# Whole-tensor preloads of the first expert, w2 in interleaved rows, and the hidden tile transposed by TensorE

## What was changed

- Expert 0's weights are loaded whole, not in halves: w1 before the third merge unit, w3 before the sixth and w2 before the eighth (`second_merge` + 2, + 5, + 7). The wait for `o_done` 28 moves from the first output unit to the sixth merge unit.
- w2 is laid out `(c p)` and not `(p c)`: partition p holds rows p, p + 128, p + 256 and p + 384, four runs of 4 KB, where it held four neighbouring rows, one run of 16 KB.
- The hidden tile is written in plain order, transposed as a whole by TensorE into bank 6 and copied out by VectorE.

```diff
-                   w2.rearrange("e (p c) n -> p e c n", c=4))
+                   w2.rearrange("e (c p) n -> p e c n", p=P))
...
-        def half_load(which, half):
-
-            n = (KC, KC, 4)[which] // 2
-            part = slice(n * half, n * half + n)
-            landing = (first_half, landed_w[1])[half][which]
-            sp.dma_start(odd_w[which][:, part, :], sources[which][:, 0, part, :]).then_inc(landing, 16)
-
         for u in range(S2 + 3 * (NF - 2), U):
             if u == second_merge + 2:
                 sp.wait_ge(o_done, 20)
-                half_load(0, 0)
-            elif u == second_merge + 3:
-                half_load(0, 1)
-            elif u >= out20:
-                if u == out20:
+                expert_load(0, odd_w, 0, landed_w[1][0])
+            elif u in (second_merge + 5, second_merge + 7):
+                if u == second_merge + 5:
                     sp.wait_ge(o_done, 28)
-                which, half = divmod(u - out20, 2)
-                half_load(1 + which, half)
+                which = (u - second_merge - 3) // 2
+                expert_load(0, odd_w, which, landed_w[1][which])
             load(u)
...
-                    if not looped and e == 0:
-                        pe.wait_ge(first_half[n], 16)
                     pe.wait_ge(landing[n], arrived)
...
-                if not looped and e == 0:
-                    pe.wait_ge(first_half[2], 16)
+                pe.wait_ge(e_hid, done + 1)
+                nc.tensor.transpose(ps[:, 6, 0:P], hid[:, :], ident).then_inc(e_T, 1)
                 pe.wait_ge(landing[2], arrived)
                 pe.wait_ge(e_hidT, done + 1)
...
-                v.tensor_tensor(hid[:, :].rearrange("p (b i) -> p i b", b=4),
-                                silu_e[:, :].rearrange("p (i b) -> p i b", b=4),
-                                ps[:, 4 + e % 2, P:2 * P].rearrange("p (i b) -> p i b", b=4), ALU.mult)\
-                    .then_inc(e_hid, 1)
-                dve.wait_ge(e_hid, done)
-                v.transpose(hid_T[:, :], hid[:, :]).then_inc(e_hidT, 1)
+                v.tensor_tensor(hid[:, :], silu_e[:, :], ps[:, 4 + e % 2, P:2 * P], ALU.mult).then_inc(e_hid, 1)
+                dve.wait_ge(e_T, done)
+                v.tensor_copy(hid_T[:, :], ps[:, 6, 0:P]).then_inc(e_hidT, 1)
```

More of the change, by code:

```diff
@@ L454, in layers_kernel @@
     landed_w = [[sem(f"{parity}_w{n}") for n in (1, 3, 2)] for parity in ("even", "odd")]
-    first_half = [sem(f"first_half_w{n}") for n in (1, 3, 2)]
     in_third3 = [sem(f"third_w{n}_in") for n in (1, 3, 2)]
@@ L461, in layers_kernel @@
     e_w1 = sem("e_w1")
-    e_up, e_silu, e_hid, e_hidT, e_y, e_yA, e_yD = (sem(n) for n in (
-        "e_up", "e_silu", "e_hid", "e_hidT", "e_y", "e_y_act", "e_y_dve"))
+    e_up, e_silu, e_hid, e_T, e_hidT, e_y, e_yA, e_yD = (sem(n) for n in (
+        "e_up", "e_silu", "e_hid", "e_T", "e_hidT", "e_y", "e_y_act", "e_y_dve"))
     comb_done, comb_added = sem("comb_done"), [sem("comb_added0"), sem("comb_added1")]
```

## The computation

```python
mixed = sigmoid(ga) * (o_a @ w_proj_a) + sigmoid(gb) * (o_b @ w_proj_b)   # "merge" units
x = x + mixed @ w_out                                                     # "out2" units
h = rms_norm(x, g_ffn)
# group and expert of each token from h @ w_group and h @ w_expert, top 2 of one group
for e in range(32):                                  # D_MODEL 1024, EXPERT_FF 512
    hid = silu(xb @ w1[e]) * (xb @ w3[e])            # w1, w3: 1024 x 512
    y = hid @ w2[e]                                  # w2: 512 x 1024
x = x + gate * y summed over the two experts of each token
```

## Baseline

| | before |
|---|---|
| time, median of 3 | 1149.3 us |
| profiled execution, own time | 1149.9 us |
| its span | 1148.1 us |
| TensorE matmul busy | 949.9 us (83%) |
| VectorE busy | 528.4 us (46%) |
| ScalarE busy | 359.9 us (31%) |
| read from HBM | 308.14 MB |
| DMA queue of SyncE | 304.66 MB, 69.6% of 16 engines' span |
| granted TensorE clock, mean | 0.938 |

### One profiled run, no edit

One profiled execution on the slowest core, in us unless ns is written; L12 is line 12 of the kernel. 1 busy time (PEld: TensorE's weight loads), 2 busy tenths in 40 slices (PEclk: granted clock), 3 DMA queues, 4 the chain that ended last, 5 costly groups with the idle time before them and its releaser, 6 DMA issues.

```text
span 1148.1 us, 23491 instructions
## 1 busy us (share of the span) xinstructions
PE 949.9 (83%) x10355; PEld 839.9 (73%) x10355; DVE 528.4 (46%) x859; ACT 359.9 (31%) x541; POOL 46.3 (4%) x43
## 2 busy tenths in 40 slices
PE   5999999889999997999999877757675767576654
PEld 5999998889999996899988866645454545454542
DVE  4545766756655656778876641212121212121212
ACT  4444555454333335343656421010100010001011
POOL 0100001300000000000110200000000000000000
PEclk9999999899999999999999979998889698889897
DMA  9754423646555553445434977999999999999993
GB/s 333 228 184 138 152 69 111 230 135 214 183 180 186 183 176 119 154 144 181 148 132 158 346 318 288 404 428 427 428 429 429 428 429 429 428 429 429 429 427 140
DMA packets 109521, 310.02 MB, mean 270 GB/s; under 512 B 5685, under 2 KB 92409, under 8 KB 96665
## 3 DMA queue, kind: packets, MB, share of 16 engines
q1 hardware_dynamic: 107712, 304.66, 69.6%
q0 software_dynamic: 1008, 4.20, 1.0%
q10 hardware_dynamic: 744, 0.35, 0.1%
HBM read 308.14 MB, written 1.05 MB: 269 GB/s over the span
## 4 chain that ended last, share of the span: by engine, by line
PE 53%; issue 41%; DVE 3%; ACT 1%; POOL 1%; DMA 0%; ACTq 0%; POOLq 0%; DVEq 0%
PE ps L682 16%; PE ps L683 16%; PE ps L684 16%; PE ps L937 1%; DVE w_lo L1334 1%; PE ps L848 1%; PE ps L836 0%; PE ps L780 0%; DMA rows<-in_g_mix 0%; PE ps L826 0%; PE ps L815 0%; PE ps L814 0%; DVE h L1424 0%; POOL stat L628 0%; ACT junk L1194 0%
## 5 line engine op out<-in xcount | busy, mean ns | idle before, releaser
L682 PE MATMUL ps<-x_hi,w_hi 128*128 128x256 f32 x928 | 266.6, 287 | 0.0
L683 PE MATMUL ps<-x_lo,w_hi 128*128 128x256 f32 x928 | 262.7, 283 | 0.0
L684 PE MATMUL ps<-x_hi,w_lo 128*128 128x256 f32 x928 | 262.7, 283 | 0.0
L1334 DVE TENSOR_TENSOR w_lo<-arena,w_hi 128x2048 fp32r<-128x2048 f32 (+3 forms) x83 | 166.3, 2006 | 53.5 <-ACT w_hi L1076 53.0
L1011 PE MATMUL ps<-arena,xg 128*32 128x128 f32 x3968 | 133.4, 295 | 59.4 <-DMA arena<-in_w 52.3
L682 PEld LDWEIGHTS ps<-x_hi,w_hi 128*128 128x128 f32 x928 | 177.2, 191 | 5.4 <-issue 4.3
L683 PEld LDWEIGHTS ps<-x_lo,w_hi 128*128 128x128 f32 x928 | 177.3, 191 | 1.6 <-issue 1.0
L684 PEld LDWEIGHTS ps<-x_hi,w_lo 128*128 128x128 f32 x928 | 177.2, 191 | 0.2
L1011 PEld LDWEIGHTS ps<-arena,xg 128*32 128x32 f32 x3968 | 120.1, 119 | 76.0 <-DMA arena<-in_w 63.6
L1076 ACT ACTIVATE w_hi<-arena 128x2048 fp32r<-128x2048 f32 (+3 forms) x83 | 138.4, 1670 | 37.7 <-PE ps L684 27.9
L1021 PE MATMUL ps<-arena,hid_T 128*32 128x256 f32 x992 | 72.0, 439 | 55.4 <-DMA arena<-in_w 35.7
(11 more groups left out here) (272 smaller groups left out, 1291.9 us busy)
## 6 DMA issues: line engine op xcount, KB each, us to landing
arena<-in_w SPq DMA_DIRECT2D x90, 2048.0 KB, 23.3
arena<-in_w_in SPq DMA_DIRECT2D x43, 1024.0 KB, 5.3
arena<-in_w_ffn_in SPq DMA_DIRECT2D x22, 1024.0 KB, 5.1
arena<-in_w_ffn_out SPq DMA_DIRECT2D x11, 1024.0 KB, 4.9
arena<-in_w_out SPq DMA_DIRECT2D x8, 1024.0 KB, 6.1
arena<-in_w SPq DMA_DIRECT2D x6, 1024.0 KB, 9.3
third_w<-in_w SPq DMA_DIRECT2D x3, 2048.0 KB, 12.8
arena<-in_w_mem_kv SPq DMA_DIRECT2D x2, 1024.0 KB, 5.9
```

Of the source, the lines that this page charges most:

```text
L682: mm(dst, l_hi, r_hi, start=start, stop=False)
L683: mm(dst, l_hi, r_lo, start=False, stop=False)
L684: return mm(dst, l_lo, r_hi, start=False, stop=stop)
L1334: v.tensor_tensor(w_lo[:, u % 3, 0:n], ring[:, u % 3, 0:n], w_hi[:, u % 3, 0:n].bitcast(F32), ALU.subtract).then_inc(lo_ready, 1)
```

## Timing with the edit

Run time went up by 1.4%.

The kernel after the change took 1166.2 us (median of four, 1166.05 to 1167.08) against 1149.1 us: slower by a factor of 1.0144 (95% interval 1.0126 to 1.0162), some 17 us. The forecast was 1155.5 us with a range of 1151 to 1160. All eight executions of it on record lie between 1161.9 and 1167.1 us. The profiled one is among the shorter: it took 1163.9 us with a span of 1162.0 us against 1148.1, so the traces differ by 13.9 us.

A forecast was written before the change was run, and what follows sets the result against it. The prediction took the DMA queue to bound the kernel from 695.46 us on, with the stream's start hanging on TensorE. Its terms: 1149.3 + 3.3 + 3 = 1155.6 us; predicted 1155.5, range 1151 to 1160.

The forecast's parts named there:

- late start of the experts' stream: Before the output units: merge weights queued behind w3 and w2 of expert 0 land late, so the stream starts 3.3 us later.
- slower stream: In the experts' stream: w2's runs shrink from 16 KB to 4 KB, costing 2.4 to 3.7 us more, taken as 3.
- The transpose: In each expert: one more TensorE matmul and a VectorE copy, both waiting for weights there, so it costs and saves nothing.
- The rival with the best claim to a gain: In the stream: w2 in 4 KB rows 3% faster, 4 us back, late merge weights hidden, 1145 us; faster given 0.07.

## Afterwards

### Why the prediction had the direction right and the size wrong

The forecast was slower, 1155.5 us as the sum of a late start of the experts' stream (3.3 us) and a slower stream (3 us); the kernel took 1166.2 us, 17 us more than before. The cause is the two things named, each about twice as large as forecast.

**The main cause is where the first expert's weights are loaded, w3 above all.** With only the new places of expert 0's loads put into the kernel before, it took 1157.7 us, a factor of 1.0071 (1.0048 to 1.0094), and the experts' stream started at 702.61 us, as with the whole change, against 695.46 before. With w3 alone moved ahead of the sixth merge unit, the stream already started 6.6 us late; with w2 alone moved ahead of the eighth, 1.0 us. The mechanism is the one foreseen: 2 MB stand in the queue before a merge unit's 0.5 MB, and TensorE waits. Moving the wait for the heads alone changed nothing (74.8 us from the last heads to the stream, 74.9 before).

**The step that failed was the size of the late start: 3.3 us in the sum, 7.0 to 7.2 us measured.** The forecast took it from the eighth unit, whose 0.5 MB come last of 5.5 MB: landing near 637 us, low part near 639.4, against a start near 636.1 in the kernel before. Measured with the whole change, the weights were taken up at 639.8 us, the low part was ready at 642.1, and the unit started at 642.88 us, against 635.89 before: 7.0 us late, and the output units were 7.05 us late behind it.

- Most of the miss is the landing, 2.8 us later than forecast. The forecast gave the 5.5 MB 2.5 us for each megabyte, the rate of one lone load, near 420 GB/s. From 624 to 640 us the queue moved 381 GB/s, although it was full (101.5% of the 16 engines' span), and the kernel before had moved 363 GB/s there. Most packets there are under 2 KB. At 381 instead of 420 GB/s the 5.8 million bytes take 1.4 us more, an estimate; the other half of the 2.8 us is open.
- Another 0.7 us is a wait that the sum did not have. TensorE needs, besides the low part, the PSUM bank of two units earlier, and in VectorE's program the product that empties that bank stands behind the new low part (low part from 640.91 to 642.14, the products from 642.06, the matmul at 642.88 us). So one late transfer holds back the bank as well. The last 0.2 us is the start before the change, 635.89 and not 636.1.

The sixth unit shows the same two steps: forecast 630 us for the landing and 2 us of waiting, measured 631.7 us and 4.31 us (low part from 632.78, the bank's product from 633.92, the matmul at 634.75 us).

**The sum also held no term for TensorE's clock, and what that costs depends on the next unit.** After the wait before the sixth unit the granted clock fell to 0.50, 1.2 GHz of 2.4. With w3 alone moved ahead, nothing else was late, and the half clock cost 2.8 us on top of a wait of 3.77. With the order alone changed, TensorE did 11 or 12 matmuls in 2 us instead of 19, over some 6 us, but the eighth unit's bank came free only 0.7 us before TensorE reached it, so the clock added at most that. With the whole change TensorE had to wait 0.89 us more for the eighth unit all the same: there, by these rows, the slower work only filled time in which it would have waited; no run held the clock apart. The Trainium skill, page "TensorE: Matmul & The Clock Gate", section "Part 1: The HAM clock gate", says that a gate between the clock source and the array lets it run at 1.2 or at 2.4 GHz, by how busy TensorE has been; the rows show both levels here.

**That the second load, w2 before the eighth unit, adds little was foreseen: 1.3 us of the 3.3.** The whole order started the stream 7.2 us late and w3 alone 6.6, though w3's 2 MB stand before the eighth unit too. w2 alone moved ahead of that unit moved the stream by 1.0 us and the time by nothing that can be seen in one run (1152.4 against 1153.0 us). With it TensorE did not wait before the eighth unit, and 4.34 instead of 2.98 us before the first output unit. The 2 MB hurt where a unit behind them has less slack than they take.

**The slower stream was right in kind, and sized at half of what it is.** With w2 alone read in 4 KB runs the kernel took 1156.5 us, a factor of 1.0054 (1.0035 to 1.0072); the stream took 440.5 us against 433.0, at 422 against 428 GB/s. The term was 3 us, taken from the plateau of one 1 MB transfer in 4 KB runs, put at 417 to 421 GB/s. The row that it names for this has 421 with slices of 398 and 468 between; 417 stands in the view of another transfer with 4 KB packets, at 300.5 to 306 us. In the stream the w2 part costs more: w2 is 47.0 of 143.5 MB of the stretch from 760 to 1100 us (11,470 packets of 4 KB), and for the whole to fall from 428 to 422 GB/s that third must run at about 410 GB/s, 4 to 5% slower. The 6.9 us of the whole change and the 7.5 us of this run, on the forecast's 142 us, say the same, 4.9 and 5.3%. The peak of a lone transfer was too kind a stand-in for a full queue. The Trainium skill, page "DMA: Bandwidth & Descriptors", section "Why small descriptors are slow (HBM only)", names a fixed cost of about 3 cycles for each packet beside its 32-byte beats. An estimate by that page of the Trainium skill, 128 beats for 4 KB against 512 for 16 KB, gives under 2% on w2; the direction agrees, and the measured loss of 4 to 5% is more, so the rest of it is open.

**The transpose was judged rightly.** Moved alone to TensorE it changed nothing: 1.0000 (0.9984 to 1.0017). In the experts TensorE waits for weights, and the queue moved 429 GB/s from 900 to 960 us with TensorE's transpose, 428 with VectorE's.

The three parts multiply to 1.0125 (1.0071 x 1.0054 x 1.0000), a little under the 1.0144 (1.0126 to 1.0162) of the whole; with the intervals of the parts themselves, 1.007 to 1.018, the two agree. In the traces they add up: 7.2 + 6.9 - 0.2 us make the 13.9. Whether the 2 to 3 us between 13.9 and 17 are more than the spread between runs (profiled 1163.9 us, median 1166.2) was not settled.

The rival with the best claim to a gain, a w2 that streams faster in 4 KB rows, is refuted by the 422 GB/s.

### What to carry to other kernels

A preload on a queue that also feeds a running stage is charged at the unit behind it: compare its bytes with the slack of that unit, taken back through every split and bank release, and put it in front of a unit that has the slack. Take the rate of the queue from the stretch where the bytes will run, here 363 GB/s and not the 420 of a lone load. Where TensorE would wait some microseconds, look at the clock after the wait: it cost 2.8 us on top of 3.8 where the next units were ready, and nothing where the next unit was late itself. In a kernel whose end is a stream of weights at full rate, the length of contiguous runs is part of the rate, even at 4 KB; take its price from a stretch with a full queue, not from one lone transfer.

### What the runs showed of the hardware

- Runs of 4 KB against 16 KB on a third of the bytes of a full queue took the mean from 428 to 422 GB/s, with 101.2% against 100.6% as the queue's share of the 16 engines' span: the engines were no less busy and moved less.
- From 624 to 640 us, with most packets under 2 KB (2253 of 2873), a full queue (101.5% of the 16 engines' span) moved 381 GB/s, and 363 at 99.3% in the kernel before; among the experts it moved 428.
- With the order alone changed, a TensorE idle time of 4.2 us was followed by about 6 us at a granted clock of 0.50. With the whole change, 4.31 us were followed by less: 0.55 and 0.60 over the next two stretches of 2 us, then 1.00. Before the change, 2.98 us and then 0.71 us of waiting at the start of the output units were followed by a stretch of 4 us with a mean of 0.62.
